# Expert weights loaded with two or four neighbouring matrix rows in one partition, 2 MB a transfer

### What does this kernel compute?

```python
def clamped_swiglu_expert(xb, w1, b1, w2, b2):
    h = xb @ w1 + b1                       # w1 (1024, 2048)
    gate = jnp.minimum(h[..., ::2], SWIGLU_LIMIT)
    up = jnp.clip(h[..., 1::2], -SWIGLU_LIMIT, SWIGLU_LIMIT)
    glu = gate * jax.nn.sigmoid(SWIGLU_ALPHA * gate)
    return ((up + 1.0) * glu) @ w2 + b2    # w2 (1024, 1024)
...
def moe_ffn(h, w_router, b_router, w1, b1, w2, b2):
    logits = (xt @ w_router + b_router).astype(jnp.float32)
    top_vals, top_idx = lax.top_k(logits, TOP_K)
    gates = jax.nn.softmax(top_vals, axis=-1)
    ...
    yb = lax.map(expert_block, (xb, block_exp))
    y = yb.reshape(n_slots, d).astype(jnp.float32) * slot_gate[:, None]
    out = jax.ops.segment_sum(y, slot_tok, num_segments=n_tok + 1)[:n_tok]
```

### What does the change do?

Row p of a weight tile is now not row p of a block of 128 rows, but one of two (first matrix) or four (second matrix) neighbouring rows that one partition holds. So a pair of first-matrix tiles is one transfer of 2 MB in runs of 16 KB, and four second-matrix tiles are one transfer of 2 MB in runs of 16 KB. The contraction order changes with it: `gather` reads every second column of `h2`, the transposes read every fourth column of `u_act`, and a second copy of the gain in that order (`g2_col`) is made at the start. The second matrix has two steps m in place of four, and SyncE waits for two first-matrix steps, or one of the larger second-matrix steps, before it issues the loads into their slots. In the first block the pieces are still loaded in halves of 1 MB.

```diff
-W1P, W2P = 8, 4
+W1P, W2P = 8, 2
...
         def w1_slot(odd, k, x):
-            return (2 * k + x + W1P * odd) % RING
+            return (4 * (k // 2) + 2 * x + k % 2 + W1P * odd) % RING
 
         def w2_slot(odd, m, x):
-            return 2 * m + x + W1P * odd
+            return 4 * m + 2 * x + W1P * odd
+
+        def w1_rows(e, kk):
+            return t["w_exp1"][0, bass.ds(e, 1), 2 * P * kk:2 * P * kk + 2 * P, :].rearrange("e (p j) n -> p (e j) n", j=2)
+
+        def w2_rows(e, m):
+            return t["w_exp2"][0, bass.ds(e, 1), 4 * P * m:4 * P * m + 4 * P, :].rearrange("e (p j) n -> p (e j) n", j=4)
...
+        def w1_load_pair(eng, e, kk, x, odd):
+            slot = w1_slot(odd, 2 * kk, x)
+            eng.dma_start(ring[:, slot:slot + 2, :], w1_rows(e, kk)).then_inc(w1_in[kk], 16)
...
+        def w2_load(eng, e, m, x, odd):
+            slot = w2_slot(odd, m, x)
+            eng.dma_start(ring[:, slot:slot + 2, :].rearrange("p s (j n) -> p (s j) n", j=2), w2_rows(e, m)).then_inc(w2_in[m], 16)
...
             def load_w2(i, es, odd):
                 for m in range(W2P):
-                    sp.wait_ge(w1_used, i * W1P + m + 1)
+                    sp.wait_ge(w1_used, i * W1P + 2 * m + 2)
                     for x in range(2):
-                        if not (is_first(i) and (m, x) in ((0, 0), (3, 0), (3, 1))):
-                            w2_load(sp, es[x], m, x, w2_piece(i, m, x, odd))
+                        w2_load(sp, es[x], m, x, odd)
 
             def load_block(i, es, odd, after_odd):
 
-                for k in range(W1P):
-                    if k < W1P // 2 and after_odd != odd:
-                        sp.wait_ge(w1_used, (i - 1) * W1P + W1P // 2 + k + 1)
+                for kk in range(W1P // 2):
+                    if kk < W1P // 4 and after_odd != odd:
+                        sp.wait_ge(w1_used, (i - 1) * W1P + W1P // 2 + 2 * kk + 2)
                     else:
-                        sp.wait_ge(w2_used, (i - 1) * W2P + k % W2P + 1)
+                        sp.wait_ge(w2_used, (i - 1) * W2P + kk % W2P + 1)
...
                     for x in range(2):
-                        w1_load(sp, i, es[x], k, x, odd)
+                        w1_load_pair(sp, es[x], kk, x, odd)
                 load_w2(i, es, odd)
...
                     mul(xT[:, 4 * b:4 * b + 4, :], ps_xg[b][:, :].rearrange("p (k n) -> p k n", k=4),
-                        pcol[:, G2 + 4 * b:G2 + 4 * b + 4].unsqueeze(2).to_broadcast([P, 4, P])).then_inc(xT_ready, 1)
+                        g2_col[:, 4 * b:4 * b + 4].unsqueeze(2).to_broadcast([P, 4, P])).then_inc(xT_ready, 1)
...
                         for tt in range(TT):
-                            ins = T.matmul(ps_xg[b][:, P * k:P * k + P], h2[:, tt, P * (4 * b + k):P * (4 * b + k) + P],
+                            cols = bass.ds(2 * P * (2 * b + k // 2) + k % 2, P, step=2)
+                            ins = T.matmul(ps_xg[b][:, P * k:P * k + P], h2[:, tt, cols],
                                            sel[:, tt, :], start=(tt == 0), stop=(tt == 1))
...
-                    pe.wait_ge(w1_in[k], (i + 1) * 32)
+                    if k % 2 == 0:
+                        pe.wait_ge(w1_in[k // 2], i * 32 + 64)
...
                     for f in range(4):
-                        cols = slice(N * b + P * f, N * b + P * f + P)
+                        cols = bass.ds(N * b + f, P, step=4)
                         ins = T.transpose(ps_act[:, b, P * f:P * f + P], u_act[:, cols], ident[:, :])
...
                 for m in range(W2P):
-                    if m % 2 == 0:
-                        pe.wait_ge(actT_ready, 2 * i + m // 2 + 1)
-                    pe.wait_ge(w2_in[m], (i + 1) * 32)
+                    pe.wait_ge(actT_ready, 2 * i + m + 1)
+                    pe.wait_ge(w2_in[m], i * 32 + 64)
                     for c in range(2):
-                        for f in (2 * m, 2 * m + 1):
+                        for f in range(4 * m, 4 * m + 4):
```

More of the change, by code:

```diff
@@ L105, in hybrid_block @@
         table = sb("table", [1, 2 + 2 * MAX_EXTRA], I32)
+        g2_row = sb("g2_row", [4, 2 * P])
+        g2_col = sb("g2_col", [P, KT])
         v_tok = ring[:, 2, :].rearrange("p (t n) -> p t n", t=TT)
@@ L162, in hybrid_block @@
         piece_in = [sem(f"piece_in{i}") for i in range(4)]
-        w1_in = [sem(f"w1_in{i}") for i in range(W1P)]
+        w1_in = [sem(f"w1_in{i}") for i in range(W1P // 2)]
         w2_in = [sem(f"w2_in{i}") for i in range(W2P)]
@@ L321, in w1_slot @@
         def w1_slot(odd, k, x):
-            return (2 * k + x + W1P * odd) % RING
+            return (4 * (k // 2) + 2 * x + k % 2 + W1P * odd) % RING
         def w2_slot(odd, m, x):
-            return 2 * m + x + W1P * odd
-        def w1_load(eng, i, e, k, x, odd):
[L329 to L335, removed]
+            return 4 * m + 2 * x + W1P * odd
@@ new lines, in w1_rows @@
+        def w1_rows(e, kk):
+            return t["w_exp1"][0, bass.ds(e, 1), 2 * P * kk:2 * P * kk + 2 * P, :].rearrange("e (p j) n -> p (e j) n", j=2)
+        def w2_rows(e, m):
+            return t["w_exp2"][0, bass.ds(e, 1), 4 * P * m:4 * P * m + 4 * P, :].rearrange("e (p j) n -> p (e j) n", j=4)
+        def w1_load(eng, i, e, k, x, odd):
+            eng.dma_start(w1_piece(i, k, x, odd).unsqueeze(1), w1_rows(e, k // 2)[:, k % 2:k % 2 + 1, :]).then_inc(w1_in[k // 2], 16)
+        def w1_load_pair(eng, e, kk, x, odd):
+            slot = w1_slot(odd, 2 * kk, x)
+            eng.dma_start(ring[:, slot:slot + 2, :], w1_rows(e, kk)).then_inc(w1_in[kk], 16)
@@ L337, in w1_piece, with w2_load_half @@
+        def w2_load_half(eng, e, m, half, dst):
+            eng.dma_start(dst, w2_rows(e, m)[:, 2 * half:2 * half + 2, :]).then_inc(w2_in[m], 16)
+        def w2_load(eng, e, m, x, odd):
+            slot = w2_slot(odd, m, x)
+            eng.dma_start(ring[:, slot:slot + 2, :].rearrange("p s (j n) -> p (s j) n", j=2), w2_rows(e, m)).then_inc(w2_in[m], 16)
         def w1_piece(i, k, x, odd):
-            if is_first(i) and k == 3:
-                return (uu[:, :], sgf[:, 0:2048])[x]
+            if is_first(i) and k // 2 == 1 and x == 1:
+                return (uu[:, :], sgf[:, 0:2048])[k % 2]
@@ L341, in w1_piece, with w2_piece @@
             return ring[:, w1_slot(odd, k, x), :]
-        def w2_piece(i, m, x, odd):
-            if is_first(i) and (m, x) == (0, 0):
+        def w2_piece(i, m, x, half, odd):
+            if is_first(i) and (m, x, half) == (0, 0, 0):
                 return hT[:, :, :].rearrange("p a b -> p (a b)").rearrange("p (k n) -> p k n", k=2)
-            return ring[:, w2_slot(odd, m, x), :].rearrange("p (k n) -> p k n", k=2)
+            return ring[:, w2_slot(odd, m, x) + half, :].rearrange("p (k n) -> p k n", k=2)
@@ L365, in hybrid_block @@
         ] + [(prow[r:r + 1, 64 * m:64 * m + 64], t[name]) for r, name in ((QG, "q_norm_gain"), (KG, "k_norm_gain"))
-             for m in range(2)]
+             for m in range(2)] + [(g2_row[:, :], t["norm2_gain"][0].rearrange("(k n) -> k n", n=2 * P))]
         @block.sync
@@ L385, in _ @@
                 stream_piece(i)
-            for x in range(2):
-                w1_load(sp, 0, x, 0, x, 0)
+            for k in range(2):
+                w1_load(sp, 0, 0, k, 0, 0)
             for i in range(5, P_BRANCH):
@@ L397, in _ @@
             sp.wait_ge(oT_ps, 4)
[L398 to L402, removed]
+            for n, (k0, x) in enumerate(((0, 1), (2, 0), (None, 1))):
+                stream_piece(P_BRANCH + 3 + n)
+                for j in range(2):
+                    if k0 is not None:
+                        w1_load(sp, 0, x, k0 + j, x, 0)
                     else:
-                        w2_load(sp, x, 3, x, w2_piece(0, 3, x, 0))
+                        w2_load_half(sp, x, 1, j, w2_piece(0, 1, x, j, 0))
             for i in range(P_WOUT, N_PIECES):
                 stream_piece(i)
-            for i, (k, x) in zip(range(P_WOUT, N_PIECES), ((6, 1), (7, 0), (7, 1), (6, 0))):
+            for i, (k, x) in zip(range(P_WOUT, N_PIECES), ((7, 0), (6, 1), (7, 1), (6, 0))):
                 sp.wait_ge(piece_used, i + 1)
@@ L411, in _ @@
                     sp.wait_ge(mT_ps, 4)
-                    for x3 in range(2):
-                        w1_load(sp, 0, x3, 3, x3, 0)
+                    for k3 in (2, 3):
+                        w1_load(sp, 0, 1, k3, 1, 0)
             sp.wait_ge(sout_ready, 1)
@@ L417, in _ @@
             sp.wait_ge(logit_ps, 1)
-            w2_load(sp, 0, 0, 0, w2_piece(0, 0, 0, 0))
+            w2_load_half(sp, 0, 0, 0, w2_piece(0, 0, 0, 0, 0))
             def load_w2(i, es, odd):
                 for m in range(W2P):
-                    sp.wait_ge(w1_used, i * W1P + m + 1)
+                    sp.wait_ge(w1_used, i * W1P + 2 * m + 2)
                     for x in range(2):
-                        if not (is_first(i) and (m, x) in ((0, 0), (3, 0), (3, 1))):
-                            w2_load(sp, es[x], m, x, w2_piece(i, m, x, odd))
```

(43 more changed lines are left out.)

### What does the profiler show before the change?

The page is one execution under the profiler, slowest core; times in us unless marked ns, Lnnn a source line. Parts: engine busy times, 40 slices in busy tenths (PEclk is TensorE's granted clock), DMA queues, the critical chain, the costliest instruction groups (busy, mean ns, idle before and its releaser), DMA issues.

```text
span 1304.1 us, 13734 instructions
## 1 busy us (share of the span) xinstructions
PE 1218.9 (93%) x5109; PEld 494.8 (38%) x5109; DVE 394.1 (30%) x897; ACT 142.0 (11%) x326; POOL 55.9 (4%) x62
## 2 busy tenths in 40 slices
PE   7969999999899999999998999899898989998987
PEld 4434444544543434334242424233342424242322
DVE  6996677611324303113030303021120303030203
ACT  2101133510200001000000101000000000010101
POOL 5550000000000000000000000000000000000000
PEclk9869999999899999899998999998989999999989
DMA  9313332695398999999999999999999999999994
GB/s 310 102 65 97 100 99 92 231 353 197 128 386 343 416 416 420 414 422 414 422 414 422 414 419 417 417 419 415 421 414 423 414 422 414 420 415 419 417 416 166
DMA packets 91448, 441.00 MB, mean 338 GB/s; under 512 B 7793, under 2 KB 7994, under 8 KB 58618
## 3 DMA queue, kind: packets, MB, share of 16 engines
q1 hardware_dynamic: 90066, 439.78, 84.0%
q0 software_dynamic: 592, 0.67, 0.3%
q10 hardware_dynamic: 760, 0.15, 0.1%
HBM read 439.53 MB, written 1.05 MB: 338 GB/s over the span
## 4 chain that ended last, share of the span: by engine, by line
PE 46%; SPq 34%; DMA 8%; DVE 7%; issue 3%; ACT 1%; DVEq 0%; ACTq 0%
SPq L335 17%; PE bank L1478 16%; SPq L330 15%; PE bank L1210 9%; DMA ring<-in_w_exp 7%; PE pair L1516 6%; PE pair L1210 3%; PE bank L1471 3%; SPq L436 2%; PE bank L1246 1%; PE t_bank L1430 1%; PE bank L1259 1%; PE y_bank L1430 1%; PE pair L1449 1%; DVE small L724 1%
## 5 line engine op out<-in xcount | busy, mean ns | idle before, releaser
L1478 PE MATMUL bank<-ring,zT 128*64 128x512 f32 x2032 | 482.2, 629 | 46.3 <-DMA ring<-in_w_exp 46.2
L1478 PEld LDWEIGHTS bank<-ring,zT 128*64 128x64 f32 x2032 | 147.9, 144 | 380.8 <-issue 297.0
L1102 DVE TENSOR_SCALAR uu<-bank 128x512 f32<-128x512 f32 x32 | 22.1, 692 | 719.6 <-PE bank L1478 719.6
L1516 PE MATMUL pair<-ring,sg 128*64 128x512 f32 x1016 | 223.3, 594 | 0.0
L1210 PE MATMUL bank<-ring,hT 128*128 128x512 f32 x288 | 130.4, 606 | 0.0
L1516 PEld LDWEIGHTS pair<-ring,sg 128*64 128x64 f32 x1016 | 72.0, 137 | 146.8 <-issue 146.8
L681 ACT ACTIVATE sg<-uu 128x512 f32<-128x512 f32 x32 | 20.2, 630 | 588.7 <-DVE uu L1102 588.7
L1210 PEld LDWEIGHTS bank<-ring,hT 128*128 128x128 f32 x288 | 54.6, 194 | 68.2 <-issue 68.2
L1471 PE MATMUL bank<-mats,ones 1*64 1x512 f32 x256 | 64.1, 641 | 0.0
L1210 PE MATMUL pair<-ring,hT 128*128 128x512 f32 x128 | 61.5, 637 | 0.0
L695 ACT COPY sg<-pair 128x512 f32<-128x512 f32 x32 | 18.7, 585 | 206.1 <-PE pair L1516 206.1
(11 more groups left out here) (306 smaller groups left out, 810.1 us busy)
## 6 DMA issues: line engine op xcount, KB each, us to landing
ring<-in_w_exp SPq DMA_DIRECT2D x381, 1024.0 KB, 20.2
ring<-in_w_in SPq DMA_DIRECT2D x22, 1024.0 KB, 5.2
ring<-in_w_proj_attn SPq DMA_DIRECT2D x4, 1024.0 KB, 9.5
ring<-in_w_out SPq DMA_DIRECT2D x4, 1024.0 KB, 5.5
ring<-in_w_proj_ssm SPq DMA_DIRECT2D x2, 1024.0 KB, 8.4
x_acc<-in_x SPq DMA_DIRECT2D x1, 1024.0 KB, 5.0
ring<-in_w_glu SPq DMA_DIRECT2D x1, 1024.0 KB, 5.2
uu<-in_w_exp SPq DMA_DIRECT2D x1, 1024.0 KB, 6.3
```

The lines of the kernel that those rows point to most:

```text
L1102: V.tensor_scalar(ga, hid[:, :, :, 0], 7.0, None, ALU.min).then_inc(g_ready, 1)
L1478: ins = T.matmul(hid[n][h, :], xT[:, k, h], w1_piece(i, k, x, odd)[:, N * n:N * n + N], start=(k == 0), stop=(k == W1P - 1))
L1516: ins = T.matmul(ps_y[h, c, :], actT[:, f, h], w2_piece(i, m, x, odd)[:, f % 2, N * c:N * c + N], start=(f == 0), stop=(f == KT - 1))
```

### How long did it take before?

| | |
|---|---|
| measured time, median of 3 | 1305.62 us |
| span of the profiled execution | 1304.1 us |
| TensorE matmul busy (PE) | 1218.9 us, 93% |
| VectorE busy (DVE) | 394.1 us, 30% |
| first-matrix matmuls (L1478), 2032 | 482.2 us, 629 ns each; idle before them 46.3 us, of it 46.2 for `ring<-in_w_exp` |
| second-matrix matmuls (L1516), 1016 | 223.3 us, 594 ns each; idle before them 0.0 |
| HBM read | 439.53 MB, 338 GB/s over the span |
| expert weight loads, 1024 KB each | 381, 20.2 us from issue to landing |
| chain that ended last | PE 46%, SyncE's DMA queue (SPq) 34%, DMA 8%, DVE 7% |

### What was predicted before the run?

The prediction took the expert weight stream, with DMA engines full, to bound the kernel: 1305.6 - 17 (faster stream) + 6.5 (given back at start and end) = 1295 us, range 1284 to 1311.

### What happened to the run time?

The edit saved 0.99% of the run time.

The kernel after takes 1292.22 us (median of 4 runs, 1290.31 to 1298.20) against 1305.80 us for the kernel before in the same comparison: a ratio of 0.9901, 95% interval 0.9882 to 0.9920, so about 13.6 us less. The forecast was 1295 us.

A forecast was written before the change was run, and what follows sets the result against it.

The forecast's parts named there:

- The main cause: Expert blocks, about 400 to 1270 us: the weight stream, not TensorE, sets the time; DMA share 1.02 at 418 GB/s.
- The rate: Expert weight stream: some 9 ns belong to each run, so 16 KB runs give about 428 GB/s against 418.
- The gain of it: Saturated stretch, some 362 MB: faster streaming saves 8 to 20 us, 17 taken in the sum.
- the coarser hand-over: First block's slots come free later, +3.5 us; last block's first-matrix weights arrive in pairs, +3 us; 6.5 us given back.
- TensorE's spare time: Expert blocks: strided reads of gather and transposes are few, and TensorE has about 9 us in 120 to spare.
- The other side that the prediction named: Expert stream: 16 KB runs no faster, coarser hand-over left, strided reads use up TensorE's slack; about 1312 us; slower 0.19.

### Why was the prediction right?

**The main cause.** For some 870 of its 1305 us the DMA engines are full with expert weights, and TensorE waits for them again and again (46.2 us in all). A stream of longer runs is faster, where a run is the unbroken stretch of bytes that goes into one partition. From 408 to 1240 us it moved 418 GB/s before and 428 GB/s after. It is the length of the run, not the size of the transfer. With runs of 8 KB the stream made 422 GB/s, and the kernel took 1304.1 us with transfers of 1 MB and 1305.0 us with transfers of 2 MB. With runs of 16 KB it made 428 GB/s, and the kernel took 1294.2 us with transfers of 1 MB (the even and the odd partitions in turn) and 1292.2 us with those of 2 MB, the change itself.

**The rate, read from two places in one trace.** The prediction took the two rates of the kernel before (422 GB/s where 8 KB runs land, 410 where 4 KB runs land), found some 9 ns for each run beside its bytes, and put 428 GB/s for 16 KB. The trace of after has 428 to 429 in its long stretches. On one of 16 engines the three rates make 160 ns for 4 KB, 311 ns for 8 KB and 612 ns for 16 KB. From the first two the bytes cost 150.8 ns for each 4 KB, and 9 ns are left over for every run; the third, which was not used for this, leaves 8 to 9.5 ns. By the same figures endless runs would reach about 434 GB/s (an estimate), so that 16 KB is some 6 short of the end. The Trainium skill, "DMA: Bandwidth & Descriptors", section "Where 436 GB/s comes from", gives 435.2 GB/s as the limit of the 16 SBUF ports; the three rates here approach that number and stay below it.

**The gain of it.** The prediction allowed 8 us, if the benefit ended at 8 KB, to 20 us, if it went on, and took 17, a value between the two. The parts measured alone are 5.8 us for the second matrix's step from 4 to 8 KB (1299.1 us against 1304.9), where the step from 418 to 422 GB/s had promised 8, and 10 to 13 us for the step from 8 to 16 KB: 10.8 in one comparison (1305.0 against 1294.2), 10.0 with transfers of 1 MB (1304.1 against 1294.2) and 12.8 with transfers of 2 MB (1305.0 against 1292.2), these two timed in different comparisons. Together that is 16 to 19 us. The benefit did go on, for which the prediction's own figure was 20. That the value between fits as well is in part chance: the first step brought 5.8 us in place of 8, and why it brought less is not shown. The prediction let the full stretch end at about 1270 us. In the trace it went on to about 1280 (411 GB/s from 1276 to 1280 us, 176 after), which is 5 MB more and changes the gain by 0.3 us.

**What the coarser hand-over gives back.** The prediction gave 6.5 us: 3.5 at the start, since a slot comes free one matmul step later, and 3 at the end, since TensorE gets its last weights in pairs. With 8 KB runs and 1 MB transfers in both, the kernel with single steps took 1299.1 us and the one with pairs 1304.1: 5.1 us slower, uncertain by some 2.6. So it has about the size that was said. At the end it is plain in the trace: TensorE starts its last weight-bound work with two steps (7.09 us at full clock) in place of one (3.65 us), 3.4 us. At the start the profile of after shows the stream 6.3 us behind by 408 us, not 3.5. Not all of that belongs to the hand-over: the second-matrix matmuls of the first block themselves began 2.9 us later (394.72 us against 391.80), and the granted clock from 376 to 388 us was 0.72 after and 0.86 before. In the kernel with 16 KB runs in 1 MB transfers, which hands over in pairs too, that clock was 0.86 as before, these matmuls began at 392.20 us, and the stream was 3.9 us behind by 408 us. So about 4 us are the hand-over, as far as one profile of each kernel can tell, and the lower clock is the likely reason for most of the rest.

**TensorE's spare time.** The prediction said that the strided reads of gather and transposes would not matter. The weight loads of the activation transposes went from 141 to 207 ns, but their matmuls only from 274 to 285 ns, and with gather that makes in one block 2.15 + 2.05 + 1.12 us for 2.05 + 1.95 + 1.04, or 0.3 us. The weight loads of the transposes before and after:

```profile
L1495 PEld LDWEIGHTS bank<-ident,uu 128*128 128x128 f32 x128 | 14.8, 141 | 10.4 <-issue 8.1 <-DVE uu L724 2.3
```

```profile
L1523 PEld LDWEIGHTS bank<-ident,uu 128*128 128x128 f32 x128 | 17.8, 207 | 9.5 <-issue 7.4 <-DVE uu L747 2.1
```

TensorE still waited 31.9 us for weights where it had waited 46.2, and the DMA engines stayed full from 408 to 1240 us (share 1.01), so in that stretch this time is not paid for. The other side that the prediction named, 16 KB runs no faster than the mixture of 4 and 8 KB and TensorE's slack used up, is answered by both numbers: 428 GB/s against 418, and 31.9 us of waiting left.

**What was not forecast.** The mechanism is as forecast, and the sum came within 3 us (1295 against 1292.2). A match as close as that is in part chance, since the measured terms are themselves known only to some 2 or 3 us. And the single profiled pair would have misled: TensorE's last wait for weights ended 14.35 us sooner, but 6.65 us were given back behind it, of which 3.4 are the hand-over and 2.8 a stretch of lower granted clock (0.71) that fell on two weight-bound steps of this execution. The same two steps took 9.90 us in the profile of the kernel with 16 KB runs in 1 MB transfers, and 7.09 us in that of the kernel with 8 KB runs in 2 MB transfers. So such a stretch can move one execution by some 3 us; whether it explains the whole spread of the kernel after (1290.3 to 1298.2 us) was not tested.

### What carries over to other kernels?

Where the DMA engines are full and wait for nobody, read the rate in stretches in which runs of different length land: two rates give the cost of a run and of its bytes, and so the rate of the next longer run before anything is built. Neighbouring rows of a matrix can share a partition at little cost if the contraction order may change, since only the small operand has to be read with a stride (here 0.3 us of TensorE in each block). Lengthen the runs, but keep the hand-over small where the stream starts and ends, for it is there that the coarser step was paid for: here it took back about 5 of 16 to 19 us. A kernel that keeps the 16 KB runs and the small hand-over was not tried.

### What did the runs show of the hardware that had not been expected?

- A transfer over 64 neighbouring partitions is slow even when the next one in the queue writes the other 64: with 1 MB transfers over partitions 0 to 63 and 64 to 127 in turn the stream made 256 GB/s and the kernel took 1981.5 us (1932 to 2033), with the DMA share at 1.01. The same 1 MB over every second partition ran at 428 GB/s. The Trainium skill, "SBUF — State Buffer", section "Door 1: The DMA port swizzle", says that partitions 0 to 63 reach 8 of the 16 ports, and gives about 218 GB/s for them. The trace agrees in direction only, with 256 GB/s for halves that follow each other. The Trainium skill, "SBUF — State Buffer", section "Can I just issue two DMAs to hit both halves?", says that only one transfer over all 128 partitions reaches all ports; here the measurement differs, since 64 alternate partitions made 428 GB/s, and it decides.
- The DMA share was 1.01 to 1.03 at 256, 410 and 428 GB/s alike, so it says that the engines are occupied, and not that they are at their best.
- The cost of about 9 ns a run is still to be seen at 8 KB: from 8 to 16 KB the rate rose by 1.4% (422 to 428 GB/s).
